# Input normalisation moved next to the modulation setup, with bf16 transposes and fewer barriers

### What is the reference?

```python
def _rms(x, w):
    xf = x.astype(jnp.float32)
    y = xf * lax.rsqrt(jnp.mean(xf * xf, axis=-1, keepdims=True) + EPS)
    return (y * w).astype(x.dtype)

def _layer(x, cond, ..., w_mod, b_mod, norm_pre_w, norm_post_w, w_in, ..., w_out):
    mod = jax.nn.silu(cond) @ w_mod + b_mod
    shift, scale, gate = jnp.split(mod, 3, axis=-1)
    h = _rms(x, norm_pre_w) * (1 + scale[:, None, :]) + shift[:, None, :]
    out, s_ssd, s_ret = _mixer(h.astype(x.dtype), ...)   # two projections by w_in,
                                                         # retention, SSD scan, w_out
    y = x + gate[:, None, :] * _rms(out, norm_post_w)
    return y.astype(x.dtype), s_ssd, s_ret
```

### What was edited?

It does four things. The barrier between the constants and the modulation stage, and the one between the modulation stage and the first unit's normalisation, are dropped; the buffers of the normalisation are placed ahead of those of the modulation stage, so that all of it lies in one segment. The normalised chunk is written as bf16 into a buffer of its own (`xnb`), there are three instead of two `xbuf`, and the transposes are bf16. Their outputs go to banks B6 and B7 (four transposes each) instead of two pairs of fp32 banks used alternately; ScalarE evicts the four of B6 and VectorE the four of B7, where before the two took turns. Last, the barrier behind the `wts` computation, ahead of the SSD scan, is dropped in both units.

```diff
--- before.py
+++ after.py
@@ -449,9 +449,10 @@
             for hh in range(2):
                 memset("pool", DRm[d][hh][:], 0.0, [f"DRm{d}{hh}"])
                 cp("dve", DRm[d][hh][64 * hh:64 * hh + 64, :, :], src[64 * hh:64 * hh + 64, :, :], [sn_, f"DRm{d}{hh}"], [f"DRm{d}{hh}"])
-        S.barrier()
-        A.release(mtmp)
-
+
+        xbuf = [A.alloc(f"xbuf{i}", [128, 1024], F32) for i in range(3)]
+        xnb = [A.alloc(f"xnb{i}", [128, 1024], BF16) for i in range(2)]
+        junk = A.alloc("junk", [128, 1024], BF16)
         m0 = A.mark()
         wflat = [A.alloc(f"wbuf{i}", [128, 8448], BF16) for i in range(2)]
         condfm = A.alloc("condfm", [128, 8, 2], F32)
@@ -487,8 +488,7 @@
         for kk in range(8):
             tr(bk[:, 2 * kk:2 * kk + 2], modrow[0:2, 2048 + kk * 128:2048 + (kk + 1) * 128], ident_f[0:2, 0:2], ["mod2"], [bn])
         cp("dve", G_fm[:].rearrange("p a b -> p (a b)"), bk[:, 0:16], [bn], ["Gfm_"])
-        S.barrier()
-        A.release(m0)
+        A.release(mtmp)
         chk("stage0")
 
         units = [
@@ -507,33 +507,37 @@
             ntg = T // 512
             hTr = lambda c: f"hT{c}"
 
-            m1 = A.mark()
-            xbuf = [A.alloc(f"xbuf{i}", [128, 1024], F32) for i in range(2)]
-            junk = A.alloc("junk", [128, 1024], BF16)
+            if ui > 0:
+                m1 = A.mark()
+                xbuf = [A.alloc(f"xbuf{i}", [128, 1024], F32) for i in range(3)]
+                xnb = [A.alloc(f"xnb{i}", [128, 1024], BF16) for i in range(2)]
+                junk = A.alloc("junk", [128, 1024], BF16)
+            else:
+                m1 = mtmp
             for c in range(nch):
-                xb = xbuf[c % 2]
-                xr = f"xb{c % 2}"
+                xb = xbuf[c % 3]
+                xr = f"xb{c % 3}"
+                xn_, xnr = xnb[c % 2], f"xnb{c % 2}"
                 dma("sp", xb[:], x_d[tok0 + c * 128:tok0 + (c + 1) * 128, :], (), [xr], xr)
                 sc = st[:, 4 * (c % 2):4 * (c % 2) + 4]
                 sr = f"st{c % 2}"
                 act(junk[:], xb[:], AF.Square, [xr], ["junk", sr], accum_out=sc[:, 0:1])
                 act(sc[:, 1:2], sc[:, 0:1], AF.Ln, [sr], [sr], scale=1.0 / 1024, bias=EPS)
                 act(sc[:, 2:3], sc[:, 1:2], AF.Exp, [sr], [sr], scale=-0.5)
-                ts("dve", xb[:], xb[:], sc[:, 2:3], None, ALU.mult, None, [xr, sr], [xr])
-                pt = pf2[c % 2]
-                pn = c % 2
-                for k in range(8):
-                    tr(pt[:, k * 128:(k + 1) * 128], xb[:, k * 128:(k + 1) * 128], ident_f, [xr], [f"B{2 * pn}", f"B{2 * pn + 1}"])
-                for k in range(8):
-                    eng = "act" if k % 2 == 0 else "dve"
-                    o = hT[:, k, c * 128:(c + 1) * 128]
-                    i_ = pt[:, k * 128:(k + 1) * 128]
-                    if eng == "act":
-                        act(o, i_, AF.Identity, [f"B{2 * pn}", f"B{2 * pn + 1}", "Afm", "shfm"], [hTr(c)],
-                            bias=sh_fm[:, k, r:r + 1], scale=A_fm[:, k, r:r + 1])
+                ts("dve", xn_[:], xb[:], sc[:, 2:3], None, ALU.mult, None, [xr, sr], [xnr])
+                for k_ in range(8):
+                    half = k_ // 4
+                    tr(pb[half][:, (k_ % 4) * 128:(k_ % 4 + 1) * 128], xn_[:, k_ * 128:(k_ + 1) * 128], ident_b[:], [xnr, "identb"], [f"B{6 + half}"])
+                for k_ in range(8):
+                    half = k_ // 4
+                    o = hT[:, k_, c * 128:(c + 1) * 128]
+                    i_ = pb[half][:, (k_ % 4) * 128:(k_ % 4 + 1) * 128]
+                    if half == 0:
+                        act(o, i_, AF.Identity, ["B6", "Afm", "shfm"], [hTr(c)],
+                            bias=sh_fm[:, k_, r:r + 1], scale=A_fm[:, k_, r:r + 1])
                     else:
-                        ts("dve", o, i_, A_fm[:, k, r:r + 1], sh_fm[:, k, r:r + 1], ALU.mult, ALU.add,
-                           [f"B{2 * pn}", f"B{2 * pn + 1}", "Afm", "shfm"], [hTr(c)])
+                        ts("dve", o, i_, A_fm[:, k_, r:r + 1], sh_fm[:, k_, r:r + 1], ALU.mult, ALU.add,
+                           ["B7", "Afm", "shfm"], [hTr(c)])
             S.barrier()
             A.release(m1)
             dumps[f"hT{ui}"] = lambda: dump(hT[:].rearrange("p a b -> p (a b)"), "hT")
```

### Where does the old version spend its time?

The page is one execution under the profiler, slowest core; times in us unless marked ns, Lnnn a source line. Parts: engine busy times, 40 slices in busy tenths (PEclk is TensorE's granted clock), DMA queues, the critical chain, the costliest instruction groups (busy, mean ns, idle before and its releaser), DMA issues.

```text
span 1309.1 us, 13847 instructions; the slowest of 8 cores (1290.3 to 1309.1 us)
## 1 busy us (share of the span) xinstructions
PE 746.9 (57%) x4080; PEld 389.6 (30%) x4080; DVE 631.0 (48%) x915; ACT 388.2 (30%) x698; POOL 431.9 (33%) x341
## 2 busy tenths in 40 slices
PE   0342399944320797865766634941874168766537
PEld 0121144423220333632332311420343123433213
DVE  3123031068872263079989950222039424599701
ACT  2034013322120475242433330222232136333301
POOL 1001232037774000053887740321036400456402
PEclk9865599966555898785888876975885568789769
DMA  3921934000003540010000027435710173001092
GB/s 54 163 72 67 166 53 77 1 17 1 1 1 52 95 65 1 1 33 1 1 1 1 1 48 114 150 128 77 125 27 17 31 125 64 15 2 34 16 161 97
DMA packets 48585, 70.50 MB, mean 54 GB/s; under 512 B 14328, under 2 KB 27642, under 8 KB 48510
## 3 DMA queue, kind: packets, MB, share of 16 engines
q0 software_dynamic: 25936, 42.08, 20.9%
q1 hardware_dynamic: 22576, 27.54, 6.9%
HBM read 102.25 MB, written 9.44 MB: 85 GB/s over the span
## 4 chain that ended last, share of the span: by engine, by line
PE 35%; DVE 24%; DMA 16%; issue 11%; ACT 6%; POOL 6%; DVEq 1%; SPq 0%; ACTq 0%; POOLq 0%
PE pf L340 32%; DMA wbufo<-w_out 4%; DMA wbufr<-w_in 4%; DVE acc L370 3%; DMA wbufs<-w_in 3%; DMA wbuf<-w_mod 3%; DVE Sf L361 2%; DVE Sb L361 2%; POOL yr L361 2%; DVE gst L383 1%; DVE t L361 1%; DVE Srb L361 1%; PE pb L344 1%; DVE ys L361 1%; ACT hT L355 1%
## 5 line engine op out<-in xcount | busy, mean ns | idle before, releaser
L340 PE MATMUL pf<-hT,wbufs 128*128 128x512 bf16 x384 | 91.8, 403 | 45.6 <-DMA wbufs<-w_in 43.5
L370 DVE SCALAR_TENSOR_TENSOR acc<-raw,convw,acc 128x1024 f32<-128x1024 f32 (+1 forms) x64 | 64.0, 1016 | 99.9 <-ACT acc L355 96.5
L340 PE MATMUL pf<-wbufo,mixT 128*128 128x512 bf16 x384 | 91.7, 404 | 34.4 <-DMA wbufo<-w_out 34.4
L340 PE MATMUL pf<-hT,wbufr 128*128 128x512 bf16 x320 | 73.9, 396 | 61.2 <-DMA wbufr<-w_in 61.2
L361 POOL TENSOR_TENSOR RFf<-cm,la 128x512 f32<-128x512 f32 x48 | 56.1, 1171 | 156.1 <-DVE wts L361 145.4
L361 POOL TENSOR_TENSOR qfm<-qT,DRm 128x512 bf16<-128x512 bf16 x48 | 61.3, 1304 | 106.6 <-ACT gs L355 83.8
L340 PE MATMUL pf<-wbufr,hT 128*128 128x512 bf16 x384 | 83.4, 379 | 2.5 <-DMA wbufr<-w_in 2.5
L361 POOL TENSOR_TENSOR SSb<-Eb,Gbm 128x512 bf16<-128x512 bf16 x48 | 65.5, 1368 | 45.0 <-PE pf L340 26.1
L340 PEld LDWEIGHTS pf<-hT,wbufs 128*128 128x128 bf16 x384 | 38.6, 102 | 98.3 <-issue 64.7
L340 PE MATMUL pf<-RFf,cm 128*128 128x512 f32 x96 | 60.6, 717 | 12.6 <-DVE Gbm L361 7.6
L361 POOL TENSOR_TENSOR yo<-yo,xbufo 128x1024 f32<-128x1024 f32 x12 | 28.1, 2344 | 119.2 <-DVE yo L370 119.2
(11 more groups left out here) (161 smaller groups left out, 1749.4 us busy)
## 6 DMA issues: line engine op xcount, KB each, us to landing
wbufr<-w_in POOLq DMA_DIRECT2D x6, 2048.0 KB, 17.3
wbufs<-w_in POOLq DMA_DIRECT2D x4, 2048.0 KB, 17.5
wbufo<-w_out POOLq DMA_DIRECT2D x4, 2048.0 KB, 23.5
wbuf<-w_mod POOLq DMA_DIRECT2D x3, 2048.0 KB, 18.3
xbuf<-x SPq DMA_DIRECT2D x12, 512.0 KB, 4.2
xbufo<-x SPq DMA_DIRECT2D x12, 512.0 KB, 4.1
y<-yo SPq DMA_DIRECT2D x12, 512.0 KB, 2.8
wbufs<-w_in POOLq DMA_DIRECT2D x2, 2112.0 KB, 28.8
```

The costliest lines, as they stand in the source:

```text
L340: S.add("pe", lambda e: e.matmul(out, lhsT=lhsT, rhs=rhs, start=start, stop=stop), reads, writes, cost=0.07 + passes * fsz(out) / 2400.0)
L370: S.add(eng, lambda e: e.scalar_tensor_tensor(out=out, in0=in0, scalar=scalar, in1=in1, op0=op0, op1=op1), reads, writes, cost=ecost(eng, ...
```

### What were the times without the change?

| | before |
|---|---|
| time, median of 2 runs | 1316.93 us (1314.91 to 1318.95) |
| the profiled execution's own time | 1310.63 us |
| its span, slowest core (core 2) | 1309.1 us |
| spans of the 8 cores | 1290.3 to 1309.1 us |
| TensorE busy (matmul) | 746.9 us, 57% |
| VectorE busy | 631.0 us, 48% |
| GpSimd busy | 431.9 us, 33% |
| ScalarE busy | 388.2 us, 30% |
| chain that ended last: TensorE, VectorE, DMA, issue | 35%, 24%, 16%, 11% |

### What did the forecast say?

No engine's throughput was taken to bind where the change acts, but a chain of loads, barriers and small evictions before the first projection; 10 + 28 + 5 + 4 = 47 us, from 1317 to about 1270 us, range 1254 to 1290.

### What happened to the run time?

The edit saved 3.2% of the run time.

| | before | after |
|---|---|---|
| time, median | 1317.23 us (10 runs) | 1273.09 us (11 runs) |
| ratio to before, 95% interval | | 0.968 [0.9655, 0.9704] |
| span, slowest core | 1309.1 us | 1272.7 us |
| median of the 8 core spans | 1303.4 us | 1262.8 us |
| TensorE / VectorE busy, slowest core | 746.9 / 631.0 us | 747.5 / 628.8 us |

The kernel became 3.2% faster, some 42 us. Each of the two medians also holds a few executions in which the cores of one die ran slower; the ratio leaves those out, which is why it gives 42 us and not the 44 us between the medians. Every engine is busy as long as before, within 2.2 us: what went away is waiting. The page of the changed kernel, its busy tenths in 40 slices of 31.8 us each, shows where.

What follows compares the result with a forecast made beforehand.

Steps and rivals of the forecast that it cites:

- About 15 us gained by the earlier modulation loads, less some 5 us to x loads on the same DMA engines: Setup: without the barrier, modulation loads follow GpSimd's memsets; about 15 us gained, less 5 us for five x loads, 10 net.
- From the factors to the end 62.8 us become 32 us plus 1 to 3 us, some 28 us gained.: First unit's normalisation: eight chunks at ScalarE's 4.0 us pace instead of 5.2, plus the last modulation block's matmuls; 28 us gained.
- Second unit, 5 us.: Second unit's normalisation: four chunks at 1.2 us less each, 5 us gained.
- The barrier before the scan, 4 us.: Before the SSD scan: the 5.91 us Sb load is on the chain and can start earlier, gaining about 4 us.
- The other side: VectorE or TensorE holds a chunk's work ahead of the modulation row.: Rival: fixed engine order plus contention delaying modulation loads leaves only some 22 us, 1295 us; within 2% was given 0.11.
- the fourth term: The barrier before the SSD scan: an earlier Sb load, 5.91 us and on the chain, gains about 4 us.

### Why was the prediction right?

The time was predicted at 1270 us and is 1273.09 us; the ratio of 0.968 is a gain of about 42 us where 47 us were forecast. The main cause is that the modulation loads (three blocks of `w_mod`) and the first loads of x, held behind two barriers before, now start at about 8 us instead of 23 us and 75 us, and that each chunk of the normalisation is handled faster; the first unit's normalisation is over at 91.7 us instead of 126.9 us (medians of the cores), 35.2 us of the 40.6 us by which the core spans fell. The "new chunk body" is what handles a chunk: the bf16 copy, three x buffers, bf16 transposes into two banks of their own, four evictions in a row on ScalarE and then four on VectorE. The "first barrier" is the one between the constants and the modulation stage. Kernels with only some of the parts show how these 35.2 us are made up, one added after another:

```
kernel                                        factors   normalisation over   step
before                                          63.89        126.85
new chunk body alone                            63.89        117.30           9.6
 + x overlapped, first barrier still there      73.45        109.55           7.8
 + first barrier dropped (changed kernel)       56.21         91.68          17.9
```

The largest part is thus the first of the two early barriers: with it alone put back the kernel took 1292.14 us, a ratio of 0.9838 instead of 0.968. The shares depend on the order in which the parts are added. Without the new chunk body and with the barrier before the scan in place, dropping the two early barriers alone gave 1295.4 us (0.9882) and ended the normalisation 20.2 us earlier, at 106.64 us; the chunk body alone gave 1299.21 us (0.9894) and 9.6 us. On top of the overlap the body is worth 15.0 us at that mark, 5.4 us more than alone. One reason stands in the trace of the kernel with the old body: its second chunk could be transposed only when the gate factors had been copied out of the bank that they share (transposes at 66.30 us, copy at 65.99 us).

Point by point:

- **"About 15 us gained by the earlier modulation loads, less some 5 us to x loads on the same DMA engines": 10 us at the factors (Afm and shfm, which the evictions need).** The loads did move from 23.34 us to 8.41 us; the factors came 7.7 us earlier. The delay from the x loads was taken too small. 15 - 7.7 gives 7.3 us in the changed kernel, and with the first barrier put back, where the modulation loads start as before but x is loaded beside them, the factors came 9.6 us later than in the kernel before. With x held back until the second block had landed, that block's matmuls started at 39.45 us instead of 46.66 us. The 5 us had been put down as an allowance, for five x loads; on the slowest core six were issued before the second block had landed (at 7.75 to 27.21 us).
- **"From the factors to the end 62.8 us become 32 us plus 1 to 3 us, some 28 us gained."** The median is 35.4 us, 27.4 us gained. The sum came out right by luck: two steps inside it were off, in opposite directions. The pace was taken as 4.0 us for all chunks; five of the seven steps between chunks were 2.9 to 4.2 us on the slowest core. ScalarE's four evictions took 2.11 us there, and the squares of five of the eight chunks had been done before the factors stood, so that only three fell into this stretch. The third modulation block took more than was set aside: between the starts of the evictions of chunk 0 and chunk 1 lie 9.0 us (56.05 to 65.06 us), of which 6.5 us are the block's matmuls; set aside were 1 to 3 us. And the last chunk starts 5.6 us after the one before. The third block's load and matmuls are on the chain of waits (load 22.69 us, matmuls from 58.13 us), where the prediction had the factors. The trace shows that wait; a kernel with the block moved back was not run.
- **"Second unit, 5 us."** The stretch from the first load of x to the end of the normalisation went from 27.9 to 24.4 us, 3.5 us, so this term was too large. 1.2 us a chunk was right for the eight chunks of the first unit (9.6 us with the new body alone), but the second unit has four. On the slowest core the evictions of the last of them start 5.6 us after those of the third (857.12 and 851.54 us), while the first steps are 2.9 and 3.1 us: the last chunk's transposes wait for its scaling, which stands in VectorE's order behind the third chunk's evictions.
- **"The barrier before the scan, 4 us."** The stretch from the first SSD matmul to the output projection's load fell from 344.1 to 341.2 us in the changed kernel, and by 5.3 us when all kernels with and without the barrier are averaged; with the barrier put back alone the ratio rose from 0.968 to 0.9746, which is 9 us with an uncertainty of 5, and 3 of the 9 us stand already ahead of the barrier. The size holds; the reason given, the load of the scan's starting state Sb on the chain of waits, is shown only in part. With the barrier kept and the states loaded ahead of it the stretch was 343.3 us instead of 345.6 us, about half of the 5.3 us by one execution each, and in the kernel before the load was on the chain of one core of the eight.
- **"The other side: VectorE or TensorE holds a chunk's work ahead of the modulation row."** In the changed kernel it did not come about for the factors, since x lands long before the second block. On VectorE it did in the kernel whose x loads waited for the second block: an addition into the modulation row, ready at about 46 us, ran at 54.35 us behind the scaling of two chunks, the factors came at 58.17 us, and the 7 us won on the load were gone (1274.38 us).

Put together by the stretches, 7.7 + 27.4 + 3.5 + 2.9 = 41.5 us against 40.6 us in the median of the spans. These are marks from one execution of each kernel; kernels that are the same up to the end of the normalisation differed there by up to 1.7 us. Each of the four is below its forecast (10, 28, 5 and 4 us).

Not separated by a run: the bf16 transposes from the grouping of the evictions, which came together in one chunk body. The traces bound the first. On the chain of waits of the kernel before stand eight fp32 transposes, 1.96 us, once in two chunks; eight bf16 ones took 1.01 us at the same granted clock of 0.50. By an estimate from these two numbers that is 0.5 us a chunk of the 1.2 us that the body gained. In the evictions each instruction waited for the other engine before, 1.1 us a pair (86.34 us ScalarE, 86.91 us VectorE, 87.42 us ScalarE), while in the changed kernel the engines hand over once a chunk.

The Trainium skill's page "DMA: Bandwidth & Descriptors" says in its section "Issuing engines are not separate DMA queues" that DMAs started by the scalar, sync or gpsimd engine run on the same 16 DMA engines and interleave. The traces agree: x is issued by SyncE and `w_mod` by GpSimd, and the second block's matmuls start at 46.66 us with the x loads beside it and at 39.45 us without.

### What carries over to other kernels?

A barrier in a setup stage costs what the slowest load behind it could have started earlier: look for a DMA issue whose queue had been idle (14.96 us here), and move that first. Work that is made early in order to overlap takes its loads from the same DMA engines, so subtract the delay of the load that the chain waits for, 7 to 10 us here beside six 512 KB loads, and remember that the early work will also stand in the fixed order of the engines: an instruction whose input is late holds up what is ready behind it. When several parts come in one change, read each off a mark in the trace, since the differences between whole runs (9 us, give or take 5) are too coarse for parts of 3 us; a mark of one execution is itself good to some 2 us here. And look at the chain of waits of more than one core: the Sb load that the fourth term rested on was on one chain of eight.

### What did the runs show of the hardware?

The same VectorE eviction of 128x128 elements took 343 ns from bf16 PSUM where it had taken 410 ns from fp32 PSUM, while ScalarE's took 458 ns from either (medians of 48). Eight bf16 transposes of 128x128 took 1.01 us and eight fp32 ones 1.96 us, both at a granted clock of 0.50 (1.2 GHz); at 64.57 us of the changed kernel, right behind the third block's 16 matmuls and at a granted clock of 1.00 (2.4 GHz), eight bf16 ones took 0.62 us. The granted clock does not explain every one of these: the first eight of the changed kernel, at 23.59 us with nothing on TensorE before them, took 1.01 us although the granted clock reads 1.00 there. And a 512 KB load of x had a median of 4.2 us from issue to landing over the twelve of the kernel before, and of 7.1 us in the run with the first barrier put back, in which six of them were issued before the second modulation load had landed.
